# Recurrent states of the sample sequences: four at a time in 32-wide tiles, states as the moving operand, retention states stored compactly

### Which function is being tuned?

```python
# SSD, one chunk; h is the state: 16 heads, 64 x 128 each, per sequence
y = einsum('btsg,btsgh,bsghp->btghp', scores, decay, xdt)
y = y + einsum('btgn,bghpn->btghp', cc, h) * exp(cum)[..., None]
h_new = h * exp(last)[..., None, None] + einsum('bsgn,bsgh,bsghp->bghpn', bc, w_end, xdt)
# retention, one chunk; s is the state: 8 heads, 64 x 64 each, per sequence
y = einsum('bhts,bshe->bthe', scores, vc)
y = y + einsum('bthd,bhde->bthe', qc, s) * inner_decay[None, :, :, None]
s_new = s * chunk_decay[None, :, None, None] + einsum('bshd,sh,bshe->bhde', kc, end_decay, vc)
```

### What does the change do?

The samples' SSD states are read as moving operands: the 8 tokens' C vectors of each sequence, padded with zeros to 32 columns (`cpad`), are the stationary operand, and the outputs of four sequences go to four strips of 32 partitions of a bank. Two groups of four accumulate in the same banks, ScalarE copies the result out, and 8 transposes turn it back. The state updates use 32-row strips of B and of the inputs, which are laid twice over the 128 partitions, and write four banks at once. Retention states are 64 wide without zero quarters, in 64- and 32-row tiles. All 8 retention states are loaded by one DMA and stored by two; all 8 SSD states are stored after both groups. The core of the diff:

```diff
@@ tensor engine: SSD
-            def ssd_inter(q, e):
-                if q == 0 and e == 0:
+            def ssd_inter(q):
+                if q == 0:
                     pe.wait_ge(s_y, TILES)
-                n, b = 2 * q + e, q + e * TWOS
-                pe.wait_ge(h0_in[n], 16)
+                    pe.wait_ge(s_bt, TILES)
+                    pe.wait_ge(c_ok, 1)
+                for i in range(STRIPS):
+                    pe.wait_ge(h0_in[STRIPS * q + i], 16)
+                for g in range(GROUPS):
+                    for i in range(STRIPS):
+                        mm = pe.matmul(mb[strip(i), 2 + g, :], cpad[:, g, seq_of(q, i), :],
+                                       h0[STRIPS * q + i][:, g * 512:(g + 1) * 512], start=q == 0, stop=q == 1)
+                mm.then_inc(hs_I, 1)
+            def ssd_inter_turn():
+                pe.wait_ge(hs_E, 1)
                 for j in range(PAIRS):
-                    mm = pe.matmul(mb[:, 3, j * SMP + b * NT:j * SMP + (b + 1) * NT], h0[n][:, j * P:(j + 1) * P],
-                                   xbc[:, 10 + j // 4, SEQ + b * NT:SEQ + (b + 1) * NT], start=True, stop=True)
-                mm.then_inc(hs_I, 1)
+                    mm = pe.transpose(mb[:, j // 4, (j % 4) * P:(j % 4 + 1) * P], itok[:, j * P:(j + 1) * P], ident)
+                mm.then_inc(hs_T, 1)
             def ssd_sums(q, g):
-                pe.wait_ge(b_seq, 2 * q + 2)
-                for e in range(2):
-                    i = 4 * q + 2 * g + e
-                    if i >= 3:
-                        pe.wait_ge(hs_n, i - 2)
-                    pe.matmul(mb[:, i % 3, :], bseq[2 * (q % 2) + e][:, g * P:(g + 1) * P], xdw[0:SMP, g * 512:(g + 1) * 512],
-                              start=True, stop=True).then_inc(hs_S, 1)
+                n = 2 * q + g
+                if n == 0:
+                    pe.wait_ge(b_seq, 2)
+                    pe.wait_ge(hs_y, 1)
+                else:
+                    pe.wait_ge(hs_n, n)
+                for i in range(STRIPS):
+                    mm = pe.matmul(mb[:, i, :], bseq_[strip(i), q, g * P:(g + 1) * P],
+                                   xdw[strip(i), g * 512:(g + 1) * 512], start=True, stop=True)
+                mm.then_inc(hs_S, 1)
@@ tensor engine: retention
                     if inter:
-                        pe.matmul(dst, rS[:, j, :], qd[:, j, :], start=True, stop=False, skip_group_check=True)
+                        for e, (r, c) in enumerate(halves_of):
+                            pe.matmul(dst[r, :], rS[:, j, e * HD:(e + 1) * HD], qd[:, j, :], start=True, stop=False,
+                                      skip_group_check=True)
...
-                        c = slice(j * P, (j + 1) * P)
-                        mm = pe.matmul(mb[:, 1, c], kw[:, c], vtok[:, c], start=True, stop=True)
+                        for e in range(2):
+                            r = slice(e * HD, (e + 1) * HD)
+                            c = slice(j * P + e * HD, j * P + (e + 1) * HD)
+                            mm = pe.matmul(mb[r, 1, j * HD:(j + 1) * HD], kw[:, c], vtok[:, c], start=True, stop=True)
...
-            def ret_sample(q):
...
+            def ret_inter():
+                pe.wait_ge(r0_in, 16)
+                for n in range(NB):
+                    b = RET_SEQ_OF[n]
                     for j in range(RP):
-                        pe.matmul(mb[:, 3, j * SMP + b * NT:j * SMP + (b + 1) * NT], rs0[b][:, j, :],
-                                  qd[:, j, b * NT:(b + 1) * NT], start=True, stop=True)
...
+                        for e in range(2):
+                            r = slice(e * HD, (e + 1) * HD)
+                            mm = pe.matmul(mb[r, 3 - e, j * SMP + b * NT:j * SMP + (b + 1) * NT],
+                                           rs0[r, n // STRIPS, n % STRIPS, j, :], qd[r, j, b * NT:(b + 1) * NT],
+                                           start=True, stop=True)
+                mm.then_inc(rs_I, 1)
+            def ret_sums(q):
...
+                for j in range(RP):
+                    for e in range(2):
+                        r = slice(e * HD, (e + 1) * HD)
+                        c = slice(j * P + e * HD, j * P + (e + 1) * HD)
+                        for i in range(STRIPS):
+                            mm = pe.matmul(mb[r, i, j * HD:(j + 1) * HD], kwm[2 * q + i // 2][strip(i % 2), c],
+                                           vtok[strip(i % 2), c], start=True, stop=True)
                 mm.then_inc(rs_S, 1)
@@ tensor engine: where they stand
-                    if S_RST <= u < S_SSD:
-                        project(u, lambda: ret_sample(u - S_RST))
-                    elif S_SST <= u < S_GATE:
-                        q = u - S_SST
+                    if u == S_RST:
+                        project(u, ret_inter)
+                    elif S_RST < u <= S_RST + 2:
+                        project(u, lambda: ret_sums(u - S_RST - 1))
+                    elif u == S_SST:
                         def beside():
-                            if u == U_GPOOL + 4:
-                                pool_mm_(3)
-                            ssd_inter(q, 0)
-                            if q > 0:
-                                ssd_sums(q - 1, 1)
+                            pool_mm_(3)
+                            ssd_inter(0)
                         project(u, beside)
-                        ssd_inter(q, 1)
-                        ssd_sums(q, 0)
-                    elif u == S_GATE:
-                        project(u, lambda: ssd_sums(TWOS - 1, 1))
+                    elif u == S_SST + 1:
+                        project(u, lambda: ssd_inter(1))
+                        ssd_inter_turn()
+                    elif S_SST + 2 <= u < S_SST + 4:
+                        q = u - S_SST - 2
+                        project(u, lambda: ssd_sums(q, 0))
+                        ssd_sums(q, 1)
@@ scalar engine
+                    if u == S_SST + 1:
+                        wait(hs_I, 2)
+                        go(act(itok[:, :], mb[:, 2:4, :].rearrange("p a n -> p (a n)"), ACT.Copy), hs_E, 1)
@@ vector engine
+                if u == S_SST + 2:
+                    ssd_add(0, 0)
+                    ssd_decayed(4, 6)
+                    ssd_add(0, 1)
+                if u == S_SST + 3:
+                    ssd_add(1, 0)
+                if u == S_SST + 4:
+                    ssd_add(1, 1)
...
+                    if u == S_SST:
+                        ssd_decayed(0, 4)
+                    if u == S_SST + 1:
+                        ssd_sample_y()
+                    if u == S_SST + 2:
+                        ssd_decayed(6, 8)
@@ gpsimd: once per layer, and the 8 memsets of the retention states go
+                wait(rs_S, 2)
+                wait(xbc_ok, CONV_CHUNKS)
+                go(G.memset(cpad[:, :, :, :], 0.0))
...
+                        ins = G.tensor_copy(cpad[:, g, q::2, NT * q:NT * (q + 1)],
+                                            xbc[:, 10 + g, SEQ:].rearrange("p (b k) -> p b k", b=NB)[:, q::2, :])
@@ sync engine
+                    sp.dma_start(rs0[:, :, :, :, :].rearrange("p q i j d -> p (q i j d)"),
+                                 a["ret0"][l].rearrange("p n j d -> p (n j d)")).then_inc(r0_in, 16)
...
-                if S_SST < s <= S_GATE:
-                    q = s - S_SST - 1
-                    for e in range(2):
-                        i = 2 * q + e
-                        sp.wait_ge(hs_n, 4 * q + 2 + e + 1)
-                        sp.dma_start(a["ssm_s"][l, q + e * TWOS], h0[i][:, :]).then_inc(h0_out[i], 16)
+                if s == S_SST + 3:
+                    for q in range(2):
+                        sp.wait_ge(hs_n, 2 * q + 2)
+                        for n in range(STRIPS * q, STRIPS * (q + 1)):
+                            sp.dma_start(a["ssm_s"][l, SEQ_OF[n]], h0[n][:, :]).then_inc(h0_out[n], 16)
```

More of the change, by code:

```diff
@@ L64, with seq_of @@
 RAW = 2
-TWOS = NB // 2
+STRIPS = 4
+def seq_of(q, i):
+    return 4 * (i % 2) + 2 * (i // 2) + q
+RET_SEQ_OF = [n // 2 + NB // 2 * (n % 2) for n in range(NB)]
+SEQ_OF = [seq_of(q, i) for q in range(2) for i in range(STRIPS)]
 S_STK = U_CONV - 1
@@ L80 @@
 POOL_SLOTS = (U_POOL, U_POOL + 1, S_SSD + 2, S_SSD + 4)
-assert S_RL + 1 < U_OUT and S_SST >= U_Z and S_GATE + PAIRS // 2 <= U_OUT
+assert S_SST == U_GPOOL + 4 and S_RL + 1 < U_OUT and S_SST >= U_Z and S_GATE + PAIRS // 2 <= U_OUT
 HALO = 3 + SEQ + NB * (3 + NT)
@@ L176, in trunk @@
         rw = work + 4 * 4608
-        rs0 = [place(f"ret0_{i}", [P, RP, P], at=rw + 4 * 512 * i if i < 3 else work + 4 * (2048 + 512 * (i - 3)))
-               for i in range(NB)]
+        rs0 = place("ret0", [P, 2, STRIPS, RP, HD], at=work + 4 * 2048)
         pmat = place("ret_probs", [P, 2, RP, CH], at=rw + 4 * 1536)
@@ L313, in trunk @@
         r_s = sem("ret_state_new")
-        r0_in = [sem(f"ret0_loaded_{i}") for i in range(NB)]
-        r0_out = [sem(f"ret0_stored_{i}") for i in range(NB)]
+        r0_in = sem("ret0_loaded")
```

(121 more changed lines are left out.)

184 lines of the change are left out of this document (75 added, 109 removed).

### What did one profiled run look like?

The page is one execution under the profiler, slowest core; times in us unless marked ns, Lnnn a source line. Parts: engine busy times, 40 slices in busy tenths (PEclk is TensorE's granted clock), DMA queues, the critical chain, the costliest instruction groups (busy, mean ns, idle before and its releaser), DMA issues.

```text
span 1069.1 us, 18920 instructions
## 1 busy us (share of the span) xinstructions
PE 1021.0 (95%) x7738; PEld 965.7 (90%) x7738; DVE 699.9 (65%) x980; ACT 433.1 (41%) x705; POOL 48.7 (5%) x154
## 2 busy tenths in 40 slices
PE   2999999999999999999879999999999999999994
PEld 1999999999999879999779999999999988899994
DVE  6694577777985457663369737776679655486444
ACT  5422453325773117522433324431267611455323
POOL 1000011110000000000010001111100000000000
PEclk9999999999999999999989999997899999999998
DMA  7434111224236233422153521122233433342213
GB/s 289 136 99 151 69 60 61 67 68 149 99 97 217 79 118 112 155 96 82 42 187 104 155 80 60 60 65 60 78 121 122 151 139 118 119 167 81 79 60 129
DMA packets 53373, 117.12 MB, mean 110 GB/s; under 512 B 28480, under 2 KB 29120, under 8 KB 51872
## 3 DMA queue, kind: packets, MB, share of 16 engines
q1 hardware_dynamic: 53024, 114.97, 31.8%
q0 software_dynamic: 256, 0.88, 0.2%
HBM read 96.00 MB, written 19.83 MB: 108 GB/s over the span
## 4 chain that ended last, share of the span: by engine, by line
PE 90%; DVE 4%; ACT 2%; DMA 1%; issue 1%; POOLq 0%; SPq 0%; DVEq 0%; ACTq 0%
PE acc L518 24%; PE acc L520 23%; PE acc L519 23%; PE misc L630 3%; PE misc L619 3%; PE misc L689 2%; PE misc L605 2%; PE misc L591 1%; PE misc L681 1%; PE misc L665 1%; PE misc L608 1%; PE misc L645 1%; DMA w_raw<-in_w 1%; PE misc L661 1%; PE misc L577 1%
## 5 line engine op out<-in xcount | busy, mean ns | idle before, releaser
L518 PE MATMUL acc<-hin,w_hi 128*128 128x288 f32 x1696 | 513.4, 303 | 17.2 <-DVE hin L1383 17.0
L519 PE MATMUL acc<-hin,w_hi 128*128 128x288 f32 x1696 | 504.5, 297 | 0.0
L520 PE MATMUL acc<-hin,w_lo 128*128 128x288 f32 x1696 | 504.4, 297 | 0.0
L518 PEld LDWEIGHTS acc<-hin,w_hi 128*128 128x128 f32 x1696 | 323.4, 191 | 34.6 <-DVE hin L1383 18.3
L795 ACT ACTIVATE w_hi<-w_raw 128x1024 fp32r<-128x1024 f32 x122 | 129.1, 1058 | 532.8 <-PE acc L520 521.3
L519 PEld LDWEIGHTS acc<-hin,w_hi 128*128 128x128 f32 x1696 | 323.6, 191 | 0.3
L520 PEld LDWEIGHTS acc<-hin,w_lo 128*128 128x128 f32 x1696 | 323.0, 190 | 0.0
L1024 DVE TENSOR_TENSOR w_lo<-w_raw,w_hi 128x1024 fp32r<-128x1024 f32 x124 | 151.4, 1221 | 212.5 <-ACT w_hi L795 212.5
L518 PE MATMUL acc<-mix,w_hi 128*128 128x288 f32 x256 | 76.2, 298 | 0.0
L520 PE MATMUL acc<-mix,w_lo 128*128 128x288 f32 x256 | 75.4, 295 | 0.0
L519 PE MATMUL acc<-mix,w_hi 128*128 128x288 f32 x256 | 75.4, 294 | 0.0
(11 more groups left out here) (203 smaller groups left out, 1140.2 us busy)
## 6 DMA issues: line engine op xcount, KB each, us to landing
w_raw<-in_w SPq DMA_DIRECT2D x124, 512.0 KB, 3.3
decay<-cum_rows SPq DMA_DIRECT2D x8, 1024.0 KB, 6.4
h<-in_ssm SPq DMA_DIRECT2D x16, 512.0 KB, 6.4
out_ssm_s<-h SPq DMA_DIRECT2D x16, 512.0 KB, 5.3
x_kept<-x SPq DMA_DIRECT2D x2, 2304.0 KB, 8.4
x<-x_kept SPq DMA_DIRECT2D x8, 576.0 KB, 7.6
x<-in_x SPq DMA_DIRECT2D x4, 576.0 KB, 5.8
out_y<-x SPq DMA_DIRECT2D x4, 576.0 KB, 2.8
```

The lines of the kernel that those rows point to most:

```text
L518: pe.matmul(out, wh, hi, start=k == 0, stop=False)
L519: pe.matmul(out, wh, lo, start=False, stop=False)
L520: return pe.matmul(out, wl, hi, start=False, stop=k == KT - 1)
```

### What were the times without the change?

| what | before |
|---|---|
| time, median of 3 runs | 1075.59 us (1063.55 to 1076.35) |
| the profiled execution: own time, span | 1070.78 us, 1069.1 us |
| PE busy | 1021.0 us, 95% of the span, 7738 instructions |
| DVE busy | 699.9 us, 65% |
| ACT busy | 433.1 us, 41% |
| POOL busy | 48.7 us, 5% |
| DMA | 117.12 MB, 53373 packets, mean 110 GB/s |
| granted TensorE clock, mean | 0.981 of full speed |

### What did the forecast say?

TensorE was taken to bound the kernel, with 90% of the span. From 1070.8 us, 38.7 (SSD) and 8 (retention) came off and 7 (waits) came back: 1031 us, given as 1029, range 1008 to 1054.

### What happened to the run time?

Run time went down by 6.7%.

The changed kernel takes 1002.06 us (median of 10 runs, 998.58 to 1004.09) where the kernel before took 1075.64 us (median of 10, 1063.55 to 1089.43) beside it: a ratio of 0.9333, 95% interval 0.9303 to 0.9362. A few executions, such as the one of 1089.43 us, ran in a slower state at a lower clock and are left out of this and all later ratios, but not out of the medians. The profiled execution took 1004.73 us, its span is 1003.1 us, 66.0 us shorter than the span before.

A forecast was written before the change was run, and what follows sets the result against it.

The forecast's parts named there:

- SSD: Sample products of states with queries and state sums on TensorE: 57.5 us go, 18.8 come, net 38.7 us saved.
- a pass of four tiles at 120 ns: New SSD products: four tiles of 32 run at once, 120 ns a pass, 7.7 us for each of two kinds.
- the transposes: SSD result turned back on TensorE: 16 new transposes add 32 passes at about 105 ns, 3.4 us.
- The wait for VectorE: SSD sums wait for VectorE's additions and second four states are wanted earlier: 3.5 us a layer, 7 us added.
- Retention: Samples' retention products and the prompt's state product on TensorE: 8 us saved in all.
- their products with the queries: Samples' retention states with queries, 13.9 us before: cost stays near that.
- the prompt's state product: Prompt's product with the retention state, about 1% of the chain: cost halves.
- The failed price: Samples' retention state sums: smaller passes at 59 ns each, 256 passes taking 15.1 us, against 18.2 us before.
- The prediction's sum: Whole kernel: 1070.8 - 38.7 - 8 + 7 = 1031 us, given as 1029.
- The base: Whole kernel before the change: the sum starts from 1070.8 us.
- The prediction's rival: SSD products: tiles of 32 don't overlap, 30.6 us for each kind, about 1077 us, not faster; no separate chance given.

### Why was the prediction right in kind and too small?

The prediction was 1029 us, with a range from 1008 to 1054; the kernel took 1002.06 us, 0.9333 of before (0.9303 to 0.9362). The direction and the mechanism held, and the range missed.

**Main cause of the measured outcome.** TensorE sets the end, and its queue lost 65.0 us between the two profiles, whose spans differ by 66.0 us: 36.1 us in the SSD products, 28.9 us in the retention products. The cause of all of the SSD part and of all that the samples' retention products gained is that tiles at different places of the array run at once: four passes on four places take the time of one. (A float32 product shows as two passes; a tile's place is given by the partitions that its operands are read from and its output is written to.) With the SSD tiles put on one place, the same number and size of products, a pass over 512 columns cost 436 ns instead of 116, and the kernel took 1060.6 us (one run); at full clock the two kinds of SSD products then stood at 56.9 us, where the kernel before has 57.5. With the samples' retention tiles on one place the kernel took 1033.3 us; by span times mean clock 17 us came back of the 17.6 that these products had lost. Narrower products alone bring nothing: a lone 64-wide pass costs 58 ns, and there are two for each old one of 112. The other 11.3 us of retention are the prompt's products, told below.

**SSD: right.** The prediction put the old cost at 57.5 us, read from the chain, and a pass of four tiles at 120 ns; it measured 116 ns for the products of the states with the samples' C vectors. Without the waits the new products cost 18.2 us where 18.8 were expected, 39.3 us less than before, and with the waits 36.1 us less. The nearness of the sum is in part luck: the transposes were priced at 32 passes and are 16, 1.8 us instead of 3.4, and the state sums took 9.0 us without their waits instead of 7.7. The Trainium skill, in "TensorE: Matmul & The Clock Gate", section "Measured speedup vs the span model", gives 3.07x for four row tiles at 512 columns. Here the four row tiles of the state sums gave 3.4x (3.62 us for a batch on one place, 1.07 us on four, both at full clock) and the four column tiles 436 / 116 = 3.8x, so both measurements are above the page's figure.

**The wait for VectorE: right in kind, too large.** The prediction allowed 7 us, for batches of sums that wait for VectorE's additions and for states wanted earlier. The trace shows 3.2 us, 1.6 us in each layer, all of it for the additions. No wait for the loads of the states shows.

**Retention: this step failed.** The prediction gave it 8 us: 3.1 for the samples' state sums, nothing for their products with the queries, about 5 for the prompt's state product. It lost 28.9 us. The failed price is that of the smaller passes, 59 ns each, taken from a row of passes of 128 columns in two 64-wide tiles: "at 59 ns, 256 passes are 15.1 us" for the sums. The sums cost 18 ns a pass and fell from 17.8 to 4.6 us; the products with the queries cost 36 ns and fell from 13.5 to 9.1 us. The 59 ns were half the price of a pass of 128 columns (a quarter of the 429 ns for 512 is 107), so they were set by the columns that moved and by two places. The new sums have 64 columns and four places: a lone pass costs 58 ns at full clock (the run with the retention tiles on one place), and four go in that time. The products with the queries lie on two places, and two go in that time. With the retention part alone the kernel took 1044.15 us, 0.9726 of before (0.9658 to 0.9794), 28 us where 8 had been given.

**What the prediction did not look at.** Two neighbouring lines got cheaper too. In the kernel before, the prompt's state product (128 wide) and the probabilities' product (64 wide) take turns, and cost 8.9 and 12.1 us; with only the first put into 64-wide tiles they cost 6.2 and 8.5 us, and the kernel 0.993 of before (0.9891 to 0.997). The second was not edited. The prediction expected only the first to halve. The Trainium skill, "TensorEngine Tiling (Array Packing)", section "Key Properties", says that a change of tiling mode drains the engine, and that tiles work independently. These runs agree: 0.37 us for the neighbour's 4 passes with the change of width, 0.22 us without. The time fits a drain; the drain itself no trace shows. The prompt's state sum, which was priced as unchanged, fell from 8.7 to 3.7 us. It too is 64 wide now, on two column places with half the columns: its first pass, which had taken 195 ns longer than the others for the change of width, no longer does, and two passes go in 58 ns where one took 112. No run has that product alone.

**The sum, set right.** The prediction's sum was 1031 us, and 1029 was given without a reason for the other 2. With 28.9 us for retention in place of 8 it is 1010 us, still inside the range; with 36.1 us for SSD, waits included, it is 1005.8, below it. The profiled execution took 1004.73 us. So retention is 21 us of the miss, the wait most of the rest.

**The base.** The sum began at 1070.8 us, the profiled execution of before, and the medians were 1075.6 and 1002.1, a fall of 73.6 us. The profiles' fall of 66.0 us leaves some 8 us, which go with the granted clock. Later runs of before at 1075 to 1076 us had a mean clock of 0.974 to 0.976, the profiled one 0.981, the changed kernel's runs 0.980 to 0.986.

**The other side.** The prediction's rival, that tiles of 32 don't overlap, would have given about 1077 us. It did not hold, but it was the right one to name: the run with the SSD tiles on one place took 59 us more than the changed kernel, 35 us by span times clock.

### What carries over to other kernels?

Where TensorE bounds the kernel and small float32 products stand in its queue, put the small operand in as weights, let the large one move, and lay neighbouring products on different rows or columns of the array: a pass then costs about a quarter with four places, half with two. The swap of the operands alone gained nothing here: on one place the products of the SSD states with the C vectors took 27.9 us, where the old form took 26.9. What it does is make the tile narrow enough for four to lie side by side. Price such a pass from its own columns, its own weight width and the number of places, not from the nearest row. Keep neighbouring products in the same tile width: a 128-wide product between 64-wide ones makes the others dearer too. When comparing times, multiply the span with the mean granted clock before a difference of 10 us is put down to the code.

### What did the runs show of the hardware?

- The granted clock fell to half (1.2 of 2.4 GHz) while TensorE was busy without a pause: 0.69 as the mean of 196 to 203 us in the changed kernel, during and after 128 passes of 8 columns in 64 x 64 tiles, and 0.78 as the mean of 720 to 760 us in the kernel before, where such products stand in blocks of 16 passes. What brings it on stays open.
- Repeated runs of one kernel differ mostly by this. Before, 1063.36 us at a clock of 0.988 and 1076.42 us at 0.974; span times clock is 1049 and 1047 us. Two kernels compared in few runs can differ by 10 us from this alone.
- The state sums in 32 x 64 tiles over four places went at 18 ns a pass (62 passes in 1.14 us), the same passes on one place at 58 ns at full clock. Passes of 512 columns on four places started 6 to 7 ns after one another and the next four after 429 ns; on one place each started 429 ns after the last.
- A change between 128-wide and 64-wide tiles cost 195 ns on the 128-wide side and 150 ns on the 64-wide side (first passes of 307 instead of 112 and 253 instead of 103 ns in the kernel before).
